# Modulation weights issued ahead of the setup loads, and the last modulation chunk split in three, in a hybrid decoder block

**Trace summary.** The page is one execution under the profiler, slowest core; times in us unless marked ns, Lnnn a source line. Parts: engine busy times, 40 slices in busy tenths (PEclk is TensorE's granted clock), DMA queues, the critical chain, the costliest instruction groups (busy, mean ns, idle before and its releaser), DMA issues.

```text
span 812.8 us, 6360 instructions; the slowest of 8 cores (807.6 to 812.8 us)
## 1 busy us (share of the span) xinstructions
PE 642.4 (79%) x2052; PEld 326.6 (40%) x2052; DVE 525.1 (65%) x1089; ACT 164.3 (20%) x390; POOL 188.1 (23%) x175
## 2 busy tenths in 40 slices
PE   2888988999999999998268677586776877648664
PEld 2834654444444577644233232332323333213121
DVE  6756875999999244324567584755848558484544
ACT  3044312201002345512211020200202002010001
POOL 1012310000000012000425425244251533415410
PEclk9578999999999999999789989899899999979999
DMA  8999675125218900156699999999999999999993
GB/s 245 311 340 342 214 250 165 52 87 172 91 65 288 274 34 1 52 206 208 207 337 341 340 337 337 326 338 342 341 332 339 334 343 338 334 335 343 338 338 123
DMA packets 28403, 206.08 MB, mean 254 GB/s; under 512 B 3665, under 2 KB 3665, under 8 KB 6865
## 3 DMA queue, kind: packets, MB, share of 16 engines
q0 software_dynamic: 21312, 153.63, 56.2%
q1 hardware_dynamic: 7056, 52.04, 19.4%
q10 hardware_dynamic: 2, 0.02, 0.0%
HBM read 205.14 MB, written 0.52 MB: 253 GB/s over the span
## 4 chain that ended last, share of the span: by engine, by line
PE 46%; DMA 33%; DVE 14%; issue 4%; ACT 2%; POOL 0%; SPq 0%; DVEq 0%; ACTq 0%
DMA kv_room<-in_experts,eid 14%; PE ps L636 12%; DMA h_room<-in_experts,eid 7%; PE ps L372 7%; PE ps L443 7%; DMA ada_room<-in_experts,eid 5%; PE ps L338 5%; DMA ring<-in_w_ada_cols 3%; DMA ring<-in_w_small 2%; PE ps L564 2%; PE ps L583 2%; PE ps L518 2%; PE ps L501 2%; PE ps L472 1%; DVE ada_row L947 1%
## 5 line engine op out<-in xcount | busy, mean ns | idle before, releaser
L636 PE MATMUL ps<-kv_room,h_room 128*128 128x512 f32 x256 | 124.6, 625 | 45.3 <-DVE h_room L1150 45.3
L636 PE MATMUL ps<-h_room 128*128 128x512 f32 x208 | 107.9, 656 | 59.9 <-DVE h_room L1150 59.7
L1158 DVE CUSTOM_DVE_ANT_0 sig<-kv_room,later 128x1024 f32<-128x1024 f32 x64 | 78.4, 1225 | 69.4 <-DMA kv_room<-in_experts,eid 69.3
L1158 DVE CUSTOM_DVE_ANT_0 sig<-h_room,later 128x1024 f32<-128x1024 f32 x52 | 63.7, 1225 | 60.7 <-DMA h_room<-in_experts,eid 60.6
L1227 POOL DMA_INDIRECT h_room<-in_experts,eid x52 | 63.8, 1227 | 158.4 <-PE ps L636 99.3
L636 PEld LDWEIGHTS ps<-kv_room,h_room 128*128 128x128 f32 x256 | 47.6, 197 | 120.9 <-DVE h_room L1150 74.1
L1227 POOL DMA_INDIRECT kv_room<-in_experts,eid x64 | 73.1, 1142 | 94.2 <-PE ps L636 89.5
L636 PEld LDWEIGHTS ps<-h_room 128*128 128x128 f32 x208 | 40.4, 207 | 124.4 <-DVE h_room L1150 86.1
L837 ACT ACTIVATE h_room<-h_room 128x1 f32<-128x1 f32 x128 | 26.0, 203 | 305.5 <-DVE h_room L1158 305.5
L372 PE MATMUL ps<-h_room,ring 128*128 128x512 f32 x128 | 55.5, 594 | 1.3 <-ACT kv_room L710 0.8
L443 PE MATMUL ps<-ring,h_room 128*128 128x512 f32 x128 | 55.1, 592 | 0.0
(11 more groups left out here) (206 smaller groups left out, 808.7 us busy)
## 6 DMA issues: line engine op xcount, KB each, us to landing
ada_room<-in_w_ada_rest POOLq DMA_DIRECT2D x16, 1024.0 KB, 5.9
ring<-in_w_gate SPq DMA_DIRECT2D x4, 2048.0 KB, 9.1
ring<-in_w_query SPq DMA_DIRECT2D x4, 2048.0 KB, 8.9
ring<-in_w_ada_cols SPq DMA_DIRECT2D x3, 2048.0 KB, 18.4
h_room<-in_xT SPq DMA_DIRECT2D x16, 256.0 KB, 18.6
ring<-in_w_up SPq DMA_DIRECT2D x2, 2048.0 KB, 12.9
ring<-in_w_out SPq DMA_DIRECT2D x2, 2048.0 KB, 9.3
ring<-in_w_ada_cols SPq DMA_DIRECT2D x2, 1024.0 KB, 11.8
```

Source lines behind the costliest of these rows:

```text
L636: last = pe.matmul(bank(half), diag[j % DIAGS], rows[j % ROWBUFS][:, D + half * HALF:D + (half + 1) * HALF], start=(j == 0), stop=(j == NP ...
L1158: dve.tensor_tensor_reduce(prod[j % 2], rows[j % ROWBUFS][:, 0:D], h2, 1.0, 0.0, ALU.mult, ALU.add, dots[:, j:j + 1]).then_inc(sem("dot_do ...
```

**Starting point.**

| what | value |
|---|---|
| time, median of 3 runs | 814.62 us (812.96 to 843.53) |
| the profiled execution, its own time | 814.6 us |
| its span on the slowest core | 812.8 us |
| spans of the 8 cores | 807.6 to 812.8 us |
| TensorE busy | 642.4 us, 79% |
| VectorE busy | 525.1 us, 65% |
| chain that ended last | PE 46%, DMA 33%, DVE 14% |
| DMA rate, first four slices of 20.3 us | 245, 311, 340, 342 GB/s |

**Task.**

```python
ada = jax.nn.silu(c) @ w_ada[l] + b_ada[l]            # c: 1024 values, w_ada: 1024 x 6144
shift1, scale1, gate1, shift2, scale2, gate2 = jnp.split(ada[:, None, :], 6, axis=-1)
h = rmsnorm(x, g_pre_mix[l]) * (1.0 + scale1) + shift1
y = token_mixer(h, positions, w_in[l], w_up_sb[l], w_up_sa[l], w_out[l])   # two kinds of attention, gated
x = x + gate1 * rmsnorm(y, g_post_mix[l])
h = rmsnorm(x, g_pre_ffn[l]) * (1.0 + scale2) + shift2
y = peer_ffn(h, w_peer_query[l], peer_sub_keys[l], peer_expert_in[l], peer_expert_out[l])
x = x + gate2 * rmsnorm(y, g_post_ffn[l])
```

**Modification.** SyncE's queue begins with the modulation chunks. The setup loads go to ScalarE's queue, the vector `c` first and with a semaphore of its own, the own tokens last. TensorE takes blocks 0 and 1 of every modulation chunk directly and VectorE blocks 2 to 7. The fourth chunk comes in three pieces, of blocks 0 to 3, 4 and 5, and 6 and 7.

```diff
@@ block.sync
-            for dst, name in ((consts_sb, "consts"), (cT, "c"), (b_cols, "b_cols"), (g_col, "g_col"), (pos_i, "pos")):
-                sp.dma_start(dst[:, :], I[name]).then_inc(sem("setup_in"), 16)
-            sp.dma_start(own_tokens, I["own"]).then_inc(sem("own_in"), 16)
-
...
                 if i == C_ADA + 3:
-                    sp.dma_start(ring[i % RING][:, 0:CHUNK // 2], src[:, 0:CHUNK // 2]).then_inc(sem("ada_first_rows_in"), 16)
-                    sp.dma_start(ring[i % RING][:, CHUNK // 2:], src[:, CHUNK // 2:]).then_inc(sem(f"ring_in{i % RING}"), 16)
+                    for first, end, name in ((0, 4, "ada_first_rows_in"), (4, 6, "ada_middle_rows_in"), (6, 8, f"ring_in{i % RING}")):
+                        rows_of = slice(first * HALF, end * HALF)
+                        sp.dma_start(ring[i % RING][:, rows_of], src[:, rows_of]).then_inc(sem(name), 16)
@@ block.tensor
-            pe.wait_ge(sem("setup_in"), 16 * 5)
+            pe.wait_ge(sem("setup_in"), 16 * 4)
...
             for n in range(4):
-                ring_wait(pe, C_ADA + n)
+                if n == 3:
+                    pe.wait_ge(sem("ada_first_rows_in"), 16)
+                else:
+                    ring_wait(pe, C_ADA + n)
                 w = ring[(C_ADA + n) % RING][:].rearrange("p (k f) -> p k f", k=KC)
                 for j in range(4 * n, 4 * n + 4):
-                    for k in range(ADA_DVE, KC):
+                    for k in range(KC - ADA_DVE):
                         last = pe.matmul(ps[:, 3, 2 * KC + j:2 * KC + j + 1], w[:, k, j % 4 * P:(j % 4 + 1) * P],
-                                         silu_c[:, k:k + 1], start=(k == ADA_DVE), stop=(k == KC - 1))
+                                         silu_c[:, k:k + 1], start=(k == 0), stop=(k == KC - ADA_DVE - 1))
@@ block.scalar
-            act.wait_ge(sem("setup_in"), 16 * 5)
+            act.dma_start(cT[:, :], I["c"]).then_inc(sem("c_in"), 16)
+            for dst, name in ((consts_sb, "consts"), (pos_i, "pos"), (b_cols, "b_cols"), (g_col, "g_col")):
+                act.dma_start(dst[:, :], I[name]).then_inc(sem("setup_in"), 16)
+            act.dma_start(own_tokens, I["own"]).then_inc(sem("own_in"), 16)
+            act.wait_ge(sem("c_in"), 16)
             act.activation(silu_c, cT, ACT.Silu).then_inc(sem("silu_ready"), 1)
@@ block.vector
-            dve.wait_ge(sem("setup_in"), 16 * 5)
+            dve.wait_ge(sem("setup_in"), 16 * 4)
...
-                order(dve.tensor_scalar(dst, w[:, 0, :], silu_c[:, 0:1], None, ALU.mult))
-                for k in range(1, ADA_DVE):
-                    if n == 3 and k == KC // 2:
+                first = KC - ADA_DVE
+                order(dve.tensor_scalar(dst, w[:, first, :], silu_c[:, first:first + 1], None, ALU.mult))
+                for k in range(first + 1, KC):
+                    if n == 3 and k == 4:
+                        dve.wait_ge(sem("ada_middle_rows_in"), 16)
+                    if n == 3 and k == 6:
                         ring_wait(dve, C_ADA + n)
                     ins = dve.scalar_tensor_tensor(dst, w[:, k, :], silu_c[:, k:k + 1], dst, ALU.mult, ALU.add)
-                    if k < ADA_DVE - 1:
+                    if k < KC - 1:
                         order(ins)
                 ins.then_inc(sem("ada_partial"), 1)
```

**Forecast.** Ahead of the first token work the load stream was taken to bound the kernel; only its 1.7 us shift reaches the end, the tail's gain not being kept: 814.6 - 1.7 = 812.9 us, range 809.0 to 816.0 us.

**After the run.** New time over old: 1.0193, so slower.

The kernel became slower: 829.71 us (median of 8 runs) against 814.42 us before (8 runs), ratio 1.0193 with a 95% interval of 1.0179 to 1.0208, so some 15.3 us. The profiled execution's span is 827.4 us against 812.8.

The account below looks back on a forecast made before the run.

Parts of the forecast that it names:

- The setup bytes remain, and on their own queue they compete with the weights. I take 1.7 us: Early issue of the first modulation weights: stream shifts 1.7 us earlier, taken between estimates of 0.8 and 2.3 us.
- The DMA engines' idle share: Early-issue estimate for 4 to 10 us: idle share 0.13 of 6.0 us lets the stream run only 0.8 us earlier.
- the 2.3 us that the rate gave: Early-issue upper estimate: bytes of 4 to 10 us at 340 GB/s take 3.7 us, so up to 2.3 us earlier.
- The kernel is bound by its stream of loads: Premise for the stretch ahead of first token work: DMA moves 340 GB/s at 16.0 to 22.4 us, 211 at 4 to 10.
- The prediction's own case for a slower kernel: At the start: own tokens land some 6 us later, fourth chunk issued late, stream hole 2 to 3 us, end 816 us.
- The tail: After the last modulation rows: columns about 2.0 us sooner; index weights landing at 43.5 us leave 0.6 us, not kept.

**Why the prediction was wrong.**

The main cause of the outcome is that the DMA engines serve SyncE's and ScalarE's queues packet for packet, and the weights' packets are 16 KB: in the first 12.5 us the two queues moved 186 and 175 packets, but 2.79 and 0.09 MB. The change put six small setup loads on ScalarE's queue while three 2 MB chunks stood in SyncE's. Each setup load then passed at one small packet for each 16 KB of weights: the own tokens landed at 28.2 us instead of 9.4, and everything that normalises tokens or uses the modulation waits for the setup. On a second chip, where the kernel before took 840.38 us, the kernel lost 16.2 us with only the setup loads moved. With only the fourth chunk's three pieces and the swapped blocks it lost nothing clear of the noise (ratio 1.0011, interval 1.0000 to 1.0023). And with the first three chunks in 2 KB packets, all else of the change kept, the own tokens landed at 15.4 us and the loss shrank from 1.93% to 0.32%.

- "The setup bytes remain, and on their own queue they compete with the weights. I take 1.7 us" is the step that failed. It counts the setup loads by their bytes and puts nothing for when they land, so the sum has 1.7 us of gain and no wait. Measured, TensorE's first product came 18.8 us later (29.42 instead of 10.58 us), waiting for the own tokens, and the kernel took 829.71 us instead of the forecast 812.9. As a gain of the stream 1.7 us was also too large: over the first 22.4 us the core moved 263 GB/s after and 254 before, 0.2 MB more, worth 0.6 us at 340 GB/s. The DMA engines' idle share had said 0.8 us, and it was nearer than the 2.3 us that the rate gave.
- "The kernel is bound by its stream of loads", at the start, held before and stopped holding. It names what ends last only while the setup comes first. After the change TensorE stood still until 29.42 us for the own tokens, and the stream itself stopped, at 0 GB/s from 28.5 to 40.8 us, for want of a free ring slot. Taken as fixed, this premise hid the loss.
- The prediction's own case for a slower kernel named the right event with the wrong size. It let the own tokens land with the first chunk, 6 us later, with a hole of 2 to 3 us in the stream, and the kernel end at 816 us. They landed with the third chunk, 18.8 us later, because five loads of 144 packets each stood ahead of them on the same queue, and the hole lasted 12.3 us. Each load of 128 rows costs about as many turns as a 2 MB chunk has rows, whatever its bytes. One such load would have come with the first chunk, as `c` did at 12.35 us; the last three of the six get through only as the weights run out.
- The tail, that is the three pieces of the fourth chunk and the swapped blocks, was read nearly rightly where it could be seen alone. From the landing of the last rows to the complete modulation columns it saved 1.5 us where 2.0 were forecast, and the next products then waited for the index weights until 43.88 us (43.5 forecast) and started at 44.01 instead of 44.14 us, so nothing of it reached the end. In the changed kernel the tail was no matter at all: VectorE came to the fourth chunk at 49.37 us without waiting for it, and from 40.84 us to the columns at 58.10 the chain was TensorE's own products, with no wait for a load.
- The step from the delay to the end: 18.8 us at TensorE's first product became 16.3 at the complete modulation columns (58.10 instead of 41.82) and 14.2 at the first gather of expert rows (410.0 instead of 395.8). Before, VectorE had waited 3.2 us for the first and third modulation chunks, and TensorE 1.4 us for a query chunk; those waits are gone in the kernel after. That the loads had had time to come, and that this is the whole of the difference, is argued from these sizes and not shown by a run.

**What to carry to other kernels.**

A second queue is not a faster way in. While large loads stand in one queue, a small load in another gets one of its rows through for each of theirs, so price it by its number of rows against theirs, not by its bytes. What the first instructions wait for goes ahead of the bulk in the same queue; being issued 0.01 us before the bulk on another queue did not help the vector `c`. If it can't go there, make the bulk's rows short, which was measured here, or the small load's rows few, which follows from the counts and was not tried. And before moving loads to feed a saturated stream, ask which load the first product waits for.

**What was not expected of the hardware.**

- A load of 4 KB spread over 128 rows took 11.6 us to land beside 16 KB rows as the first of its queue (`c`) and 23.9 us as the fifth (`g_col`); with all loads in SyncE's queue ahead of the weights these two took 2.7 and 2.5 us.
- The turns of SyncE's and ScalarE's queues were equal for weight rows of 2, 4 and 16 KB: 853 to 802, 591 to 559 and 186 to 175 packets in the first 12.5 us.
- With short rows beside the small setup packets the rate was lower: in the first 12.5 us the core moved 181 GB/s with 2 KB rows, 203 with 4 KB, 230 with 16 KB. So cutting the rows repairs the wait and gives part of it back. Whether the short packets or the later issue of the many loads lowers the rate, these runs don't separate.
